# Bias and first evictions ahead of the queries, key transposes and maxima woven between a tile's products, and six more adaLN units on TensorE behind the tiles

**Profile.** One profiled execution on the slowest core, in us unless ns is written; L12 is line 12 of the kernel. 1 busy time (PEld: TensorE's weight loads), 2 busy tenths in 40 slices (PEclk: granted clock), 3 DMA queues, 4 the chain that ended last, 5 costly groups with the idle time before them and its releaser, 6 DMA issues.

```text
span 610.6 us, 8505 instructions; the slowest of 8 cores (600.8 to 610.6 us)
## 1 busy us (share of the span) xinstructions
PE 532.5 (87%) x3294; PEld 426.6 (70%) x3294; DVE 359.5 (59%) x714; ACT 192.4 (32%) x456; POOL 97.7 (16%) x65
## 2 busy tenths in 40 slices
PE   2699897298676899997799999999997968999996
PEld 2344394244233655557799999999997858999995
DVE  0002197755565757764355555555546688999985
ACT  1341274342211244431221111111125333333345
POOL 0204014320000000000100000000002494444410
PEclk8599998599787799997988888888887998999999
DMA  8999840000006399989999999999999005899900
GB/s 243 338 333 349 263 152 0 0 1 1 0 2 220 110 335 340 334 273 330 341 335 325 345 341 341 334 317 346 344 342 339 9 14 193 289 319 315 325 30 34
DMA packets 22072, 140.46 MB, mean 230 GB/s; under 512 B 2448, under 2 KB 2448, under 8 KB 13712
## 3 DMA queue, kind: packets, MB, share of 16 engines
q1 hardware_dynamic: 22032, 139.92, 68.6%
HBM read 139.39 MB, written 0.52 MB: 229 GB/s over the span
## 4 chain that ended last, share of the span: by engine, by line
PE 55%; DVE 13%; ACT 3%; issue 1%; DMA 1%; POOL 1%; DVEq 0%; ACTq 0%
PE ps L1333 25%; PE ps L1342 9%; PE ps L1356 3%; PE ps L1248 3%; PE ps L1057 3%; PE ps L1286 3%; DVE w_lo L955 3%; PE ps L1236 2%; DVE mx L850 2%; PE ps L1255 2%; PE ps L1237 2%; DMA ada<-adr_dram 1%; PE ps L1170 1%; PE ps L1280 1%; DVE s L280 1%
## 5 line engine op out<-in xcount | busy, mean ns | idle before, releaser
L1333 PE MATMUL ps<-h,slot 128*128 128x147 f32 (+1 forms) x1408 | 194.1, 301 | 8.0 <-DVE cv L964 4.8
L1333 PEld LDWEIGHTS ps<-h,slot 128*128 128x128 f32 x1408 | 191.1, 208 | 10.6 <-issue 9.2
L727 DVE SCALAR_TENSOR_TENSOR ada<-ada,crow 128x1024 f32<-128x1024 f32 x80 | 95.0, 1221 | 15.8 <-DMA ada<-adr_dram 15.2
L671 ACT ACTIVATE cu<-ps,cst 128x145 f32<-128x145 f32 (+1 forms) x88 | 38.3, 459 | 106.3 <-PE ps L1333 106.3
L963 DVE SCALAR_TENSOR_TENSOR cv<-ps,cst,cu 128x145 f32<-128x145 f32 (+1 forms) x88 | 31.4, 357 | 58.6 <-ACT cu L671 58.4
L423 POOL TENSOR_TENSOR slot<-slot,gate_rows 128x1024 f32<-128x1024 f32 x22 | 54.8, 2501 | 42.5 <-DMA slot<-ffn_dram 41.9
L1057 PE MATMUL ps<-wks,xb 128*128 128x512 f32 x128 | 61.5, 634 | 0.0
L1342 PE MATMUL ps<-gt,slot 128*128 128x145 f32 x352 | 56.0, 323 | 0.0
L1342 PEld LDWEIGHTS ps<-gt,slot 128*128 128x128 f32 x352 | 53.9, 222 | 0.0
L403 POOL TENSOR_TENSOR h<-x,rb 128x588 f32<-128x588 f32 (+2 forms) x3 | 4.6, 1525 | 280.4 <-ACT rb L442 280.4
L1057 PEld LDWEIGHTS ps<-wks,xb 128*128 128x128 f32 x128 | 25.6, 206 | 29.0 <-issue 27.9
(11 more groups left out here) (174 smaller groups left out, 666.9 us busy)
## 6 DMA issues: line engine op xcount, KB each, us to landing
slot<-ffn_dram SPq DMA_DIRECT2D x44, 1536.0 KB, 12.0
ada<-adr_dram SPq DMA_DIRECT2D x80, 512.0 KB, 13.6
eu<-ade_dram SPq DMA_DIRECT2D x8, 1024.0 KB, 27.4
xb<-xk_dram SPq DMA_DIRECT2D x5, 1024.0 KB, 27.3
wq<-wq_dram SPq DMA_DIRECT2D x4, 1024.0 KB, 29.0
wo<-wo_dram SPq DMA_DIRECT2D x2, 2048.0 KB, 13.3
wkv<-wkv_dram SPq DMA_DIRECT2D x1, 2048.0 KB, 11.0
poolw<-pool_dram SPq DMA_DIRECT2D x1, 1024.0 KB, 8.3
```

The costliest lines, as they stand in the source:

```text
L671: act.activation(cu[g % 2][z][:, 0:w - 2], ps[:, 2 * (g % 2) + z, 1:w - 1], ACT.Identity, bias=cst[:, cw(l, 3, z) + i:cw(l, 3, z) + i + 1] ...
L727: dve.scalar_tensor_tensor(w[:, :], w[:, :], 1.0, crow[:, :], ALU.mult, ALU.mult, accum_out=macc[:, f:f + 1]).then_inc(ada_dve, 1)
L1333: mm = pe.matmul(ps[:, 2 * (g % 2) + z, 0:w], slot[g % NS][:, c:c + P], h[:, k, a:b], start=k == 0, stop=k == FT - 1)
```

**Old kernel.**

| what | before |
|---|---|
| median of three runs | 610.64 us |
| the profiled execution, its own time | 612.38 us |
| its span, slowest core (all: 600.8 to 610.6) | 610.6 us |
| granted TensorE clock, by core | 0.883 to 0.947 |
| TensorE matmul busy | 532.5 us (87%) |
| VectorE busy | 359.5 us (59%) |
| ScalarE busy | 192.4 us (32%) |
| GpSimd busy | 97.7 us (16%) |
| chain that ended last | TensorE 55%, VectorE 13%, ScalarE 3% |
| tiles' products (L1057) | 61.5 us busy |
| maxima's reductions (L850) | 31.9 us busy |
| adaLN pieces on VectorE (L727) | 80, 1.22 us each |
| GpSimd's sums of squares (L374), mean | 2.19 us |
| transfers, ring of pieces | 0.5 MB each |
| transfers of wo, two, and of x | 2 MB each, and 0.6 MB |
| transfer rate, 340 to 400 us | 338 GB/s |

**Computes.**

```python
for i in range(2):
    sh1, sc1, g1, sh2, sc2, g2 = split(silu(c) @ ada_w[i] + ada_b[i], 6)
    hx = rmsnorm(x, norm_w[i, 0]) * (1 + sc1) + sh1
    hc = rmsnorm(xc, norm_w[i, 0]) * (1 + csc1) + csh1   # from c_ctx
    if i == 0:
        q, k, v = hx @ wqkv            # 16 query heads, 4 key heads of 64
        kc, vc = hc @ wkv
        q, k, kc = rmsnorm per head (gains); q, k = rope_2d(q), rope_2d(k)
        dx = softmax(q @ [kc, k].T / 8) @ [vc, v] @ wo
    else:
        dx = (pooled(hx) - hx) @ w + b, scaled
    x = x + g1 * dx
    hx2 = rmsnorm(x, norm_w[i, 1]) * (1 + sc2) + sh2
    x = x + g2 * (silu(gate) * val) @ w_down   # dwconv(hx2 @ w_up), 2 x 2816
return rmsnorm(x, final_norm)
```

**Modification.** The bias and units 4 to 7 come ahead of tiles 2 and 3, and the transfers are put in that order. The first two ropes of the keys get a buffer each and run ahead of the queries' ropes. Transposes alternate between two PSUM banks, and transposes and maxima are placed inside the products of tiles 4 to 9. Six more units of adaLN are computed on TensorE behind tile 9, so that 68 pieces are left of 80. The ring's first seven pieces are issued behind the last of these units. The diff, cut:

```diff
@@ -24,7 +24,8 @@
 KV = 2 * NKV * HD
 NU = 2 * D // AU
 NF = 2 * NMOD * FT
-NR = NF - 2 * FT
+NL = 6
+NR = NF - 2 * FT - 2 * NL
 WINDOWS = (2, 4, 8, 16)
 EPS = 1e-6
 PARTNER = [(f + 16) % 32 for f in range(32)]
@@ -89,7 +90,7 @@
         k_l1 = at("k_l1", [P, NKV, NKEY], 104.75 * KB, fp32r)
         vt = at("vt", [P, KT, NKV * HD], 124.75 * KB)
         kk = at("kk", [P, 4, NKV * HD], 134.75 * KB)
-        kr = at("kr", [P, 2, NKV, 2, HD], 138.75 * KB)
+        kr = [at(f"kr{i}", [P, 2, NKV, 2, HD], o * KB) for i, o in enumerate((138.75, 184.75))]
         SQ = (4 * 2 * NW + 31) // 32 * 32
         HB = 142.75 * KB
         kg = [at(f"kg{i}", [P, 2 * NW], HB + i * SQ) for i in range(2)]
@@ -186,10 +187,14 @@
         MOD_BANK, XS_BANK, XS_COL, OWN_COL, MROW_BANK, S_COL = 6, 7, 0, 64, 7, 128
         S_BANK = (5, 3, 7)
         ROW_BANK, BIAS_BANK, BKV_BANK = (4, 5), 4, (5, 6)
-        Q_BANK, QSS_BANK, T_BANK = (4, 5), (6, 3), 2
+        Q_BANK, QSS_BANK, T_BANK = (4, 5), (6, 3), (2, 7)
+        LATE_BANK = 7
         MX_BANK = (4, 5, 6, 3)
         ROW_END = 2
         DEN_BANK, RDEN_BANK = 6, (7, (0, 1))
+
+        def t_bank(t):
+            return T_BANK[t % 2] if t < KT - 2 else T_BANK[0]
 
         def kv_bank(t):
             return t if t < 4 else t % 2
@@ -230,7 +235,8 @@
         NH_E = NU // 2
         EU = list(range(NH_E, NU)) + list(range(NH_E))
         PIECES_S, PIECES_F = 2, 2
-        MODB = 3 * FT
+        MODB = 3 * FT - 2 * NL
+        F0 = 2 * FT + 2 * NL
 
         def pieces_s(s):
             return range(min(NR, PIECES_S * s), min(NR, PIECES_S * (s + 1)))
@@ -314,21 +320,19 @@
             sp.dma_start(cst[:, :], cst_d[:, :]).then_inc(cst_in, 16)
             sp.dma_start(wkv[:, :, :], wkv_d[:, :, :]).then_inc(wkv_in, 16)
             tokens(0)
-            for i in range(NH_E):
+            for i in range(NU):
                 early(i)
-            tokens(1)
-            tokens(OB)
-            for i in range(NH_E, NU):
-                early(i)
+            for b in (1, OB, 2, 3, CB):
+                tokens(b)
             sp.dma_start(tab[:, :, :], tab_d[:, :, :]).then_inc(tab_in, 16)
             sp.dma_start(own[:, :], own_d[:, :]).then_inc(own_in, 16)
-            tokens(2)
             for g in range(4):
                 sp.wait_ge(eu_rows, g + 1)
                 sp.dma_start(wq[g][:, :, :], wq_d[g]).then_inc(wq_in[g], 16)
-            tokens(3)
-            tokens(CB)
-            sp.wait_ge(eu_rows, NU)
+            for u in range(NL):
+                sp.wait_ge(*((late_rows, u - 2) if u >= 3 else (eu_rows, NH_E + u + 1)))
+                sp.dma_start(eu[NH_E + u % 3][:, :, :], ade_d[NU + u]).then_inc(late_in[u % 3], 16)
+            sp.wait_ge(late_rows, NL)
             for r in range(NJ):
                 piece(r)
             left = list(range(NJ, NR))
@@ -379,13 +383,11 @@
@@ -379,13 +383,11 @@
 
             for i, b in enumerate(SQ_ORDER):
                 x_adds(b, 2 * i)
-                if b == 2:
-                    pool.wait_ge(kq_ps, 4)
-                    pool.wait_ge(xadd, i + 1)
-                    pool.memset(k_l1[HD:HD + 1, :, :].bitcast(fp32), 1.0).then_inc(kone_ready, 1)
-                    pool.wait_ge(kone_ready, 1)
+            pool.wait_ge(kq_ps, 4)
+            pool.wait_ge(xadd, len(SQ_ORDER))
+            pool.memset(k_l1[HD:HD + 1, :, :].bitcast(fp32), 1.0).then_inc(kone_ready, 1)
+            pool.wait_ge(kone_ready, 1)
             pool.wait_ge(kv_ps, KT)
-            pool.wait_ge(xadd, len(SQ_ORDER))
             pool.memset(selo[:, :, :], 0.0).then_inc(pool_step, 1)
             pool.wait_ge(pool_step, 2 * len(SQ_ORDER) + 1)
             for n in range(2):
@@ -506,26 +508,18 @@
             scaled(2)
             scaled(3)
             x_rstd(0)
+            for i in range(NH_E, NU):
+                taken_row(i)
             x_squares(1)
-            x_squares(OB)
-            x_rstd(1)
-            taken_row(4)
-            taken_row(5)
-            own_rstd()
-            taken_row(6)
-            taken_row(7)
-
             act.wait_ge(brow_ps, 1)
             act.activation(brow[:, :], ps[:, BIAS_BANK, :], ACT.Copy).then_inc(brow_ready, 1)
-            act.wait_ge(own_scaled, 1)
-            act.wait_ge(shift_ready, NH_E)
-            for k in range(FT // 2):
-                act.activation(xo[:, k, :], xo[:, k, :], ACT.Identity, bias=shp[:, k, 0:1], scale=nA1[:, k, 0:1]).then_inc(h_own, 1)
             for z in range(2):
                 act.wait_ge(bkv_ps, z + 1)
                 act.activation(bkv[z][:, :], ps[:, BKV_BANK[z], :], ACT.Copy).then_inc(bkv_ready, 1)
-            for k in range(FT // 2, FT):
-                act.activation(xo[:, k, :], xo[:, k, :], ACT.Identity, bias=shp[:, k, 0:1], scale=nA1[:, k, 0:1]).then_inc(h_own, 1)
+            x_rstd(1)
+            x_squares(OB)
+            own_rstd()
+            x_squares(2)
 
             def k_squares(t):
                 act.wait_ge(k_taken, t + 1)
@@ -570,58 +564,77 @@
 
             def k_high(t):
                 act.wait_ge(kt_ps, t + 1)
-                act.activation(k_hh[:, :, t * P:(t + 1) * P], ps[:, T_BANK, :].rearrange("p (j c) -> p j c", c=P), ACT.Copy).then_inc(khh_ready, 1)
+                act.activation(k_hh[:, :, t * P:(t + 1) * P], ps[:, t_bank(t), :].rearrange("p (j c) -> p j c", c=P), ACT.Copy).then_inc(khh_ready, 1)
 
             def q_rows(j):
                 act.wait_ge(qhi_ready, 3 * (j // 2 + 1))
                 act.activation(q_hm[j][lo, :], q_hl[j][lo, :], ACT.Copy).then_inc(qhm_ready, 1)
 
+            def own_modulated(k0, k1):
+                act.wait_ge(own_scaled, 1)
+                act.wait_ge(shift_ready, NH_E)
+                for k in range(k0, k1):
+                    act.activation(xo[:, k, :], xo[:, k, :], ACT.Identity, bias=shp[:, k, 0:1], scale=nA1[:, k, 0:1]).then_inc(h_own, 1)
+
+            def late_row_of(u):
+                act.wait_ge(late_rows, u + 1)
+                if u >= 2:
+                    act.wait_ge(late_cols, u - 1)
+                act.activation(row[u % 2][:, :], ps[:, LATE_BANK, 0:AU], ACT.Copy).then_inc(late_row, 1)
+
             k_squares(0)
             k_squares(1)
             k_rstd(0)
+            x_rstd(2)
+            own_modulated(0, FT // 2)
+            k_squares(2)
+            own_modulated(FT // 2, FT)
+            k_squares(3)
+            k_rstd(1)
+            x_squares(3)
             copied(0)
             rstd_of(0)
+            x_rstd(3)
             copied(1)
-            k_squares(2)
-            k_squares(3)
+            x_squares(CB)
             rstd_of(1)
-            x_squares(2)
             copied(2)
+            q_high(0)
+            x_rstd(CB)
             rstd_of(2)
-            q_high(0)
-            k_rstd(1)
             copied(3)
             rstd_of(3)
-            x_rstd(2)
             k_high(0)
             k_high(1)
-            x_squares(3)
+            act.wait_ge(scale_ready, NH_E)
+            for k in range(FT // 2):
+                act.activation(xb[CB][:, k, :], xb[CB][:, k, :], ACT.Copy, scale=nA1[:, k, 1:2]).then_inc(ctx_scaled, 1)
             q_high(1)
             k_high(2)
             k_high(3)
+            for k in range(FT // 2, FT):
+                act.activation(xb[CB][:, k, :], xb[CB][:, k, :], ACT.Copy, scale=nA1[:, k, 1:2]).then_inc(ctx_scaled, 1)
             k_squares(4)
-            x_rstd(3)
-            x_squares(CB)
+            for j in range(NKV):
+                q_rows(j)
             k_squares(5)
             k_rstd(2)
-            act.wait_ge(scale_ready, NH_E)
-            for k in range(FT):
-                act.activation(xb[CB][:, k, :], xb[CB][:, k, :], ACT.Copy, scale=nA1[:, k, 1:2]).then_inc(ctx_scaled, 1)
             k_high(4)
             k_high(5)
             k_squares(6)
-            x_rstd(CB)
             k_squares(7)
             k_rstd(3)
-            for j in range(NKV):
-                q_rows(j)
             k_high(6)
             k_high(7)
             k_squares(8)
             k_squares(9)
             k_rstd(4)
+            late_row_of(0)
+            late_row_of(1)
             k_high(8)
             k_high(9)
+            for u in range(2, NL):
+                late_row_of(u)
 
             def max_row(j):
                 act.wait_ge(mrow_ps, j + 1)
@@ -722,7 +735,7 @@
             def piece(r):
                 if r == 0:
                     dve.wait_ge(crow_ready, 1)
-                f, w = 2 * FT + r, ada[r % NJ]
+                f, w = F0 + r, ada[r % NJ]
                 dve.wait_ge(ada_in[r % NJ], 16 * (r // NJ + 1))
                 dve.scalar_tensor_tensor(w[:, :], w[:, :], 1.0, crow[:, :], ALU.mult, ALU.mult, accum_out=macc[:, f:f + 1]).then_inc(ada_dve, 1)
 
@@ -750,17 +763,19 @@
                     link(dve.scalar_tensor_tensor(at0[:, :, :], c, 1.0, ab, ALU.add, ALU.add))
                     nw = cst[:, C_NW + k:C_NW + k + 2].unsqueeze(2).broadcast_to([P, 2, 2])
```

(200 more changed lines are left out.)

**Estimate beforehand.** The prediction took TensorE's holes and slowed tiles ahead of attention as what could be won, with TensorE setting the feed-forward pace. Attention 12 us earlier, less 7 us for late transfers, gave -5 us: 605.5 us, range 595 to 614.

**Outcome.** The kernel now needs 3.4% less time.

The changed kernel takes 589.17 us (median of four runs), and the kernel before 616.25 us (its first three and one beside them). One execution after (603.36 us) and two before (621.85 and 627.28 us) were slow ones and are left out of the comparison. What is left is 588.39 to 589.64 us against 609.16 to 610.64 us, a ratio of 0.966 with a 95% interval of 0.962 to 0.969: faster by 3.4%. The forecast was 605.5 us with a range from 595 us, so the change brought some 21 us where 5 had been booked.

A forecast was written before the change was run, and what follows sets the result against it.

The forecast's parts named there:

- the twelve pieces: Mostly in the feed-forward stage: taking them off VectorE, 1.22 us each, brings nothing, as TensorE sets the pace there.
- The start of attention: Ahead of attention: attention starts near 199 us in place of 211.4 us, 12 us earlier.
- The bias: Ahead of tiles 2 and 3: moved about 14 us earlier, so first evictions and ropes run under these tiles.
- the waits for GpSimd between the projections: Ahead of attention: GpSimd's sums of squares now gate TensorE, estimated at 7 us of new waits.
- The tiles and maxima ahead of attention: Ahead of attention: 32 us of holes, and tiles that ran slowed, the latter worth about 6 us by estimate.
- The late units: Behind tile 9, ahead of attention: six units at 1.07 us for rows and about 0.5 us for columns cost 10 us.
- What is given back: In attention: pieces issued later, the last landing about 78 us into it instead of 67, booked as a 7 us loss.
- the side that had a chance of 0.20: Whole kernel: the outcome of being faster by over 2%, given a chance of 0.20.

**Why the prediction was wrong.**

**The main cause of the measured outcome.** The change brought 21 us, as layer 0's feed-forward part became shorter, from 153.5 to 158.8 us on the eight cores to 133.7 to 135.3 us, since 28 adaLN pieces are fetched and multiplied beside its weights and not 40. A block of it (one of 22) needs one slot of weights of 1.5 MB, and two pieces of 0.5 MB travelled with it: 2.6 MB, 7.8 us at the 338 GB/s that the DMA engines moved when full, where TensorE needs 6.0 us at full clock. (The Trainium skill, "DMA: Bandwidth & Descriptors", Specifications, gives about 358 GB/s as the limit from memory for one core. The trace's 338 GB/s at a DMA share of 1.00 lies somewhat below.) VectorE waited for the pieces in its order ahead of the block's convolution, 42.8 us in all on the fastest core, and TensorE for VectorE, 17.4 us; with 28 pieces no core of the changed kernel had either wait. With the 12 pieces left out of the kernel before and nothing else changed, cores at a mean granted clock of 0.92 or more spanned 585.1 us in place of 608.1 us; with all 80 pieces put back into the changed kernel they spanned 605.9 us. It is the transfers and not VectorE's work on the pieces: with the 80 products kept and only the last 12 transfers left out, they spanned 594.0 us, and once the transfers had ended, two products a block left TensorE busy for 30 of 30 us at 6.0 us a block. The 9 us between 594.0 and 585.1 us are put down to the 28 transfers being wanted in 14 blocks and not in 20, which no run shows by itself.

**The step that failed.** The prediction said that the twelve pieces lie mostly in the feed-forward part, where TensorE sets the pace, and bring nothing. They brought 20 us and more. On the slowest core TensorE was indeed busy for 60 of 60 us. But it was so at a clock of 0.81, at which a block takes it 7.2 us, 158.7 us for 22. By chance that is also about the pace of the transfers. The cores at full clock had the same length with TensorE waiting, 421 records in 60 us and not 482. The DMA share of 1.00 stood in the same row, and the clock, too, was a term that the sum left out.

**The clock's part.** On the slowest core both limits were lifted together: it had 0.81 before and 0.98 after in this part. At 0.81 the part takes 158.7 us with 28 pieces too: six cores of the woven kernel without late units and with 12 pieces left out showed 158.6 to 158.9 us, and the two at full clock 134. So the full gain needs the full clock. Cores at a mean clock of 0.92 or more gained 19.3 us (603.0 to 583.7), and the slowest core's span 24.0 us; most of the difference is that four cores, the slowest one among them, ran the part at 0.81 in the profiled execution before, and none after. On another chip, where every execution of the change had cores at low clocks, nothing of the gain was left in the median of the whole kernel: 637.7 us, and 634.6 us before the change. Why the clock is low in some executions and on some cores is not settled. The pause ahead of the part does not decide it: without it all eight cores had 0.98 to 0.99 in one kernel and six had 0.81 in another. The Trainium skill, "TensorE: Matmul & The Clock Gate", Seeing it yourself, tells of a limiter of the peak current that takes a whole die to 13/16 of the clock, 81.2%. The traces agree on the 0.81 and not on the whole die: cores 2 and 3 were at 0.81 and cores 0 and 1, of the same die, at 1.00, from 340 to 400 us.

**The start of attention.** Booked: 12 us earlier, at 199 us. Measured: 14.5 us, at 196.9 us. The bias came 15.6 us earlier where about 14 were forecast, and the waits for GpSimd between the projections were 5.2 and 3.2 us where 7 us were booked. Both are near. The tiles and maxima ahead of attention took 64.3 us of TensorE in place of 72.1, 8 us less where 6 were estimated.

**The late units.** Booked at 10 us on the path. They do keep TensorE busy for 10.5 us, but on the path they cost 1 or 2 us: without them attention started at 193.9 to 197.1 us on six cores, with them at 197.0 to 198.8 us on four cores of the same chip. Without them TensorE waits for VectorE's maxima (4.3 us in one piece behind the last tile), and its clock was 0.72 from 166 us to the start of attention, where in the changed kernel, on its own chip, it was 0.94 (from 168 us). The term was counted by TensorE's busy time in a stretch where it would have waited. That the sum for this start came within 2 us of the measured one does not make this term right.

**What is given back.** The prediction had the pieces late at the end of attention, the last at 78 us into it, and booked 7 us. The mechanism is right and the size was too small: the last piece was multiplied at 85.6 us, TensorE's pause ahead of the output projection grew from 3.9 to 16.3 us, and on the slowest core the feed-forward part started 2.5 us later than before, so all of the lead was gone. The change with all 80 pieces shows it alone: cores at a mean clock of 0.92 or more spanned 605.9 us, and 608.1 us before. Where the ring was filled early and there were no late units, the pause was 3.9 us and such a lead brought 15.8 us.

**The sum.** Forecast -12 + 7 = -5 us, and measured about -14.5 + 17 for the stretches ahead of the feed-forward part, -23.9 for it and -2.6 behind it, on the slowest core. 589.17 us lies outside the range of 595 to 614 us, and on the side that had a chance of 0.20.

**What to carry to other kernels.**

A TensorE that is busy for all of a window is not yet what bounds it: look at the granted clock in the row, and at a core with the full clock, and see whether that one waits. A stretch with the DMA engines at a share of 1.00 can have a second bound behind a busy TensorE. The share alone does not tell, as TensorE ran 482 records in 60 us beside a share of 1.00 in one kernel here and 421 in another; the waits do. Moving transfers out of it into a stretch with idle DMA engines can be worth their whole time, here 6.3 MB or 19 us at 338 GB/s. A lead won early is only worth what the transfers can follow: move their start along with it.

**What the hardware showed beside.**

The clock of 0.81 came by pairs of cores. In the part named above it was on cores 2 to 5 and not on 0, 1, 6 and 7 in the kernel before, and on cores 2 to 7 and not on 0 and 1 in another kernel on another chip, each time for the whole part. Three chips differed much in how often they lowered it: the kernel before took 609 us at its best on one, and 624.3 and 623.2 us on the two others, while its cores at a mean clock of 0.92 or more spanned 601 to 611 us on all three.
